# Tokens in parts of 1, 1, 2, 2 and 2 blocks of 128 instead of four parts of two blocks, in a hybrid block of recurrence, latent attention and expert lookup

### What is the reference?

```python
# x: 1024 tokens x 1024; 16 meta tokens stand ahead of them as keys and as the start of the recurrence
proj = h @ w_in                       # 4 x 1024 (recurrence), 384 + 256 + 64 (latents), 2 x 1024 (gates)
ya = hgrn2_branch(q, f, i, g) @ w_proj_hgrn    # 8 heads, S_t = diag(f_t) S_{t-1} + (1 - f_t) i_t^T, chunks of 16
yb = mla_branch(cq, ckv, kr) @ w_proj_mla      # 16 heads, causal; keys and values are projected from the latents
h = layer_norm(ALPHA * h + (sigmoid(ga) * ya + sigmoid(gb) * yb) @ w_out)

def peer_ffn(h):                      # 8 heads, 128 experts for each token
    q = h @ w_query
    s = q . sub_keys                  # 2 x 128 scores for each head
    s_top, i_top = top_k(s, 16)       # 16 x 16 candidates, the best 16 of them are the experts
    gates = softmax(best)
    a = sum_d(u_table[experts] * h)   # one row of 1024 for each token and expert
    act = gelu(a) * gates
    return sum_k(act * v_table[experts])

h = layer_norm(ALPHA * h + peer_ffn(h))
```

### Which lines change?

The parts hold 1, 1, 2, 2 and 2 blocks. `BLOCKS` gives the sizes, `FIRST` the first block of each part, and what was a constant of 256 tokens is the part's own size: the width of the products, the number of pairs of chunks, of attention items and of ranking steps. `QUOTA` has five rows now: 128 steps in each of the parts 1 and 2, 256 in each of the parts 3 and 4, and 48 for the ranking behind the last part, as before. Buffers keep the size of two blocks. In parts of one block the projections for the next attention head and the work beside the recurrence are put at twice the density.

```diff
-TOK = 256
-PARTS = SEQ // TOK
-NB = TOK // P
+BLOCKS = (1, 1, 2, 2, 2)
+PARTS = len(BLOCKS)
+FIRST = [sum(BLOCKS[:i]) for i in range(PARTS + 1)]
+PART = [i for i, n in enumerate(BLOCKS) for _ in range(n)]
+PLACE = [b for n in BLOCKS for b in range(n)]
+MAXB = max(BLOCKS)
+MAXT = MAXB * P
 NBLK = SEQ // P
 KEYS = META + SEQ
 CHUNK = 16
 PAIR = 2 * CHUNK
-NPAIR = TOK // PAIR
+MAXPAIR = MAXT // PAIR
 HG = 8
...
 STAGES = ("hgrn", "latent", "attend", "mix", "norm")
-QUOTA = {1: (44, 10, 140, 48, 14), 2: (44, 10, 142, 46, 14), 3: (44, 10, 146, 44, 12), 4: (48,)}
+QUOTA = {1: (44, 6, 56, 16, 6), 2: (40, 8, 56, 16, 8), 3: (44, 10, 144, 44, 14), 4: (44, 10, 146, 44, 12), 5: (48,)}
 SPARE = 12
...
-    return TOK * (part - 1) - SPARE + sum(QUOTA[part][:n]) + int(x * QUOTA[part][n])
+    return sum(sum(QUOTA[i]) for i in range(1, part)) - SPARE + sum(QUOTA[part][:n]) + int(x * QUOTA[part][n])
+
+
+def sizes(part):
+
+    n = BLOCKS[part]
+    return n, n * P, n * P // PAIR, FIRST[part]
+
+
+def pairs(g):
+
+    part, h = divmod(g, HG)
+    if part == PARTS:
+        return HG * SEQ // PAIR
+    return (HG * P * FIRST[part] + h * P * BLOCKS[part]) // PAIR
...
-            nk, nfull = META + TOK * (part + 1), NB * (part + 1)
+            nk, nfull = META + P * FIRST[part + 1], FIRST[part + 1]
...
-            return [(what, arg, i * 8 // len(out)) for i, (what, arg) in enumerate(out)]
+            if BLOCKS[part] == 1:
+                early = sum(what in ("qr", "qn", "kn") for what, _ in out)
+                return [(what, arg, i * 3 // early if i < early else 3) for i, (what, arg) in enumerate(out)]
+            return [(what, arg, i * 4 * BLOCKS[part] // len(out)) for i, (what, arg) in enumerate(out)]
...
-            for n in range(NB * MH):
+            for n in range(BLOCKS[part] * MH):
                 ITEMS[part, n] = []
-                tiles = list(range(NB * part + n % NB + 2))
+                tiles = list(range(FIRST[part] + n % BLOCKS[part] + 2))
...
-                    sp.dma_start(XT, a["xt"][part + 1]).then_inc(sem["xt_in"], 16)
-                    sp.wait_ge(sem["wo"], 2 * NB * (part + 1))
+                    sp.dma_start(XT[:, :, 0:P * BLOCKS[part + 1]], columns_of(part + 1)).then_inc(sem["xt_in"], 16)
+                    sp.wait_ge(sem["wo"], 2 * FIRST[part + 1])
...
-                        last = mm(wide(2)[:, TOK * j:TOK * j + TOK], wpq[j][:, kt, :], HT[:, kt, :], kt == 0, kt == KD - 1)
+                        last = mm(wide(2)[:, tok * j:tok * j + tok], wpq[j][:, kt, :], HT[:, kt, 0:tok], kt == 0, kt == KD - 1)
...
+                NB, TOK, NPAIR, first = sizes(part)
+
+                def bank(i):
+                    return bank_of(i, TOK)
...
-                                last = mm(bank(b), w[:, kt, :], XT[:, kt, :], kt == 0, kt == KD - 1)
+                                last = mm(bank(b), w[:, kt, :], XT[:, kt, 0:TOK], kt == 0, kt == KD - 1)
...
-                        for _ in range(4 if part else 2):
+                        for _ in range((32 if part else 16) // NPAIR):
...
-                        until(goal(part, "hgrn", (h + (p + 1) / 10) / HG))
+                        until(goal(part, "hgrn", (h + 0.8 * (p + 1) / NPAIR) / HG))
...
-                    product(bank(j), lambda kt: WC[j][:, kt, :], lambda kt: XT[:, kt, :]).then_inc(sem["cj"], 1)
+                    product(bank(j), lambda kt: WC[j][:, kt, :], lambda kt: XT[:, kt, 0:TOK]).then_inc(sem["cj"], 1)
...
                             last = product(wide(b)[:, TOK * z:TOK * z + TOK], lambda i: wr[:, i, z, :],
-                                           lambda i: cqn[:, i, :], QT)
+                                           lambda i: cqn[:, i, 0:TOK], QT)
...
-                    yield from wave(lambda s: dve.max(tV(s)[:, 0:8], S(s)), 2 * NB, 1, "dv", B1)
-                    yield from wave(lambda s: dve.max_index(tI(s)[:, 0:8], tV(s)[:, 0:8], S(s)), 2 * NB, 2, "dv", B1)
-                    yield from wave(lambda s: dve.match_replace(S(s), tV(s)[:, 0:8], S(s), big), 2 * NB, 3, "dv", B1)
-                    yield from wave(lambda s: dve.max(tV(s)[:, 8:16], S(s)), 2 * NB, 4, "dv", B1)
-                    yield from wave(lambda s: dve.max_index(tI(s)[:, 8:16], tV(s)[:, 8:16], S(s)), 2 * NB, 5, "dv", B1)
...
+                    yield from wave(lambda s: dve.max(tV(s)[:, 0:8], S(s)), 2 * nb, 1, "dv", B1)
+                    yield from wave(lambda s: dve.max_index(tI(s)[:, 0:8], tV(s)[:, 0:8], S(s)), 2 * nb, 2, "dv", B1)
...
-                        next(following_gates, None)
-                        rank_on(5)
-                        until(goal(part, "hgrn", (h + (p + 1) / 10) / HG))
+                        for _ in range(MAXPAIR // NPAIR):
+                            next(following_gates, None)
+                        rank_on(40 // NPAIR)
...
-                        product(bank(b), lambda kt: w[:, kt, :], lambda kt: x[:, kt, :], kn_).then_inc(sem[name], 1)
+                        product(bank(b), lambda kt: w[:, kt, :], lambda kt: x[:, kt, 0:TOK], kn_).then_inc(sem[name], 1)
...
                     B, k = divmod(n, NSEL)
-                    part = B // NB
-                    if B % NB == 0 and k % TOP == 0:
+                    part = PART[B]
+                    if PLACE[B] == 0 and k % TOP == 0:
                         pool.wait_ge(sem["eidx"], PH * part + k // TOP + 1)
                     if n >= NU:
                         pool.wait_ge(sem["udot"], n - NU + 1)
                     pool.indirect_dma_start(UR[n % NU], None, a["u"], bass.IndirectOffsetOnAxis(
-                        ap=EIDX2[part % 2][:, B % NB, k:k + 1], axis=0)).then_inc(got_u[n % NU], 16)
+                        ap=EIDX2[part % 2][:, PLACE[B], k:k + 1], axis=0)).then_inc(got_u[n % NU], 16)
                 T = q - LAG
```

More of the change, by code:

```diff
@@ L197, in build_program @@
         VR = [new(D) for _ in range(NV)]
[L198 to L202, removed]
+        HB2 = [new3(MAXB, D) for _ in range(2)]
+        EIDX2 = [new(MAXB * NSEL).bitcast(U32).rearrange("p (b k) -> p b k", b=MAXB) for _ in range(2)]
+        VIDX2 = [new(MAXB * P).bitcast(U32).rearrange("p (b t) -> p b t", b=MAXB) for _ in range(2)]
+        GATE2 = [new3(MAXB, NSEL) for _ in range(2)]
+        EF = new3(MAXB, NSEL)
         GA = [new(NSEL) for _ in range(2)]
@@ L211, in build_program @@
         BASE = top[0]
-        XT = new3(KD, TOK)
-        YH = new3(HG, TOK)
-        YM = new3(MH, TOK)
+        XT = new3(KD, MAXT)
+        YH = new3(HG, MAXT)
+        YM = new3(MH, MAXT)
         scratch = top[0]
-        at(scratch - MH * TOK)
+        at(scratch - MH * MAXT)
         wF, wG, wQ, wI = (new3(KD, P) for _ in range(4))
[L219 to L222, removed]
+        heads = [new(MAXT) for _ in range(20)]
+        sg, sg2, _, _, _, _, _, qd16, ki, ks16, qd32, ks32, isb, ksT, sc, _, y1, sqh, std, _ = heads
+        fmw = new(MAXT + 1)
+        Dpw = new(MAXPAIR)
         Spp = [new(P) for _ in range(2)]
@@ L233, in build_program @@
         attend = top[0]
-        csq = new3(QT + KVT, TOK)
-        cstd, crs, kta, ktb = (new(TOK) for _ in range(4))
+        csq = new3(QT + KVT, MAXT)
+        cstd, crs, kta, ktb = (new(MAXT) for _ in range(4))
         assert top[0] <= hgrn_end
         at(hgrn_end)
-        HT = new3(KD, TOK)
+        HT = new3(KD, MAXT)
         rank = top[0]
@@ L241, in build_program @@
         wsk = new3(2, P)
[L242 to L255, removed]
+        qT = new3(2, MAXT)
+        SS = new4(2, MAXB, P)
+        tv = new4(2, MAXB, TOP)
+        ti = new(2 * MAXB * TOP).bitcast(U32).rearrange("p (x y z) -> p x y z", x=2, y=MAXB)
+        tif = new4(MAXB, 2, TOP)
+        CA = new3(MAXB, TOP * TOP)
+        bv = new3(MAXB, TOP)
+        bs = new(MAXB * TOP).bitcast(U32).rearrange("p (x y) -> p x y", x=MAXB)
+        bs2 = new(2 * MAXB * TOP).bitcast(U32).rearrange("p (x y z) -> p x y z", x=MAXB, y=TOP)
+        bsf = new4(MAXB, TOP, 2)
+        OH = new(MAXB * TOP * 2 * TOP)
+        osum = new4(MAXB, TOP, 2)
+        ge, gd = (new3(MAXB, TOP) for _ in range(2))
+        gs, gr = new(MAXB), new(MAXB)
         WC = [wF, wG, wQ, wI, HT.rearrange("p a b -> p (a b)")[:, 0:KD * P].rearrange("p (x y) -> p x y", x=KD),
@@ L262, in build_program @@
         at(attend)
-        qn = [new(TOK) for _ in range(2)]
-        qr = [new(TOK) for _ in range(2)]
-        qra, qrb = (new(TOK) for _ in range(2))
+        qn = [new(MAXT) for _ in range(2)]
+        qr = [new(MAXT) for _ in range(2)]
+        qra, qrb = (new(MAXT) for _ in range(2))
         kn = [new(KEYS) for _ in range(2)]
@@ L272, in build_program @@
         at(scratch)
-        MIX = new3(KD, TOK)
+        MIX = new3(KD, MAXT)
         wa, wga, wgb = (new3(KD, P) for _ in range(3))
         wb = new3(MH, P)
-        sga, sgb, mm1, mm2 = (new(TOK) for _ in range(4))
-        at(scratch - MH * TOK)
+        sga, sgb, mm1, mm2 = (new(MAXT) for _ in range(4))
+        at(scratch - MH * MAXT)
         WO = [new3(KD, D // 2)]
```

(79 more changed lines are left out.)

225 lines of the change are left out of this document (120 added, 105 removed).

### Where does the old version spend its time?

One profiled execution on the slowest core, in us unless ns is written; L12 is line 12 of the kernel. 1 busy time (PEld: TensorE's weight loads), 2 busy tenths in 40 slices (PEclk: granted clock), 3 DMA queues, 4 the chain that ended last, 5 costly groups with the idle time before them and its releaser, 6 DMA issues.

```text
span 5076.9 us, 51986 instructions
## 1 busy us (share of the span) xinstructions
PE 4230.3 (83%) x19476; PEld 2594.7 (51%) x19476; DVE 2543.2 (50%) x6173; ACT 665.3 (13%) x1420; POOL 2269.8 (45%) x2052
## 2 busy tenths in 40 slices
PE   8988988878978888899989888899989755666676
PEld 6876867755446576555556576555547431000000
DVE  2522027877533488644533488655543386444420
ACT  0112011112100111111200111122210010000000
POOL 0000001135755323567655322466655345777765
PEclk9989998889999899999889899999999876566689
DMA  4311434468999766889889866788889777999998
GB/s 144 117 42 42 139 140 158 132 223 267 335 342 366 284 216 233 293 319 335 296 312 369 298 215 215 272 310 316 298 305 360 274 246 274 372 395 402 409 374 338
DMA packets 370761, 1367.54 MB, mean 269 GB/s; under 512 B 41296, under 2 KB 45648, under 8 KB 363600
## 3 DMA queue, kind: packets, MB, share of 16 engines
q0 software_dynamic: 294912, 1073.87, 58.1%
q1 hardware_dynamic: 74448, 286.15, 15.8%
q10 hardware_dynamic: 1152, 4.19, 0.2%
HBM read 1359.85 MB, written 4.19 MB: 269 GB/s over the span
## 4 chain that ended last, share of the span: by engine, by line
PE 51%; DVE 16%; POOL 13%; DMA 12%; issue 7%; ACT 2%; DVEq 0%; PEldq 0%; PEld 0%; SPq 0%; ACTq 0%; POOLq 0%
PE PS L434 50%; DMA ARENA<-in_v,ARENA 10%; POOL ARENA L1582 7%; POOL ARENA L1572 7%; DVE ARENA L1074 3%; ACT ARENA L809 1%; PE PS L725 1%; DVE ARENA L1369 1%; DMA ARENA<-in_wout 1%; DVE ARENA L1254 1%; DVE ARENA L1313 1%; DVE ARENA L1259 1%; DVE ARENA L1218 1%; DVE ARENA L1246 1%; DVE ARENA L1472 1%
## 5 line engine op out<-in xcount | busy, mean ns | idle before, releaser
L434 PE MATMUL PS<-ARENA 128*128 128x256 f32 (+7 forms) x15184 | 3459.8, 464 | 748.7 <-DMA ARENA<-in_v,ARENA 437.1
L434 PEld LDWEIGHTS PS<-ARENA 128*128 128x128 f32 (+3 forms) x15184 | 2057.0, 177 | 2017.1 <-DMA ARENA<-in_v,ARENA 1000.7
L1572 POOL DMA_INDIRECT ARENA<-in_u,ARENA x1024 | 1161.8, 1135 | 2310.8 <-DVE ARENA L1074 1238.3
L1074 DVE CUSTOM_DVE_ANT_0 ARENA<-ARENA 128x1024 f32<-128x1024 f32 x1024 | 1224.5, 1219 | 362.0 <-DMA ARENA<-in_u,ARENA 361.1
L1582 POOL DMA_INDIRECT ARENA<-in_v,ARENA x1024 | 1107.8, 1082 | 477.0 <-issue 244.3
L809 ACT ACTIVATE ARENA<-PS 128x256 f32<-128x256 f32 (+6 forms) x608 | 261.1, 442 | 2678.2 <-PE PS L434 2675.4
L1472 DVE TENSOR_REDUCE ARENA<-PS 128x1 f32<-128x144 f32 (+7 forms) x128 | 99.2, 775 | 639.2 <-PE PS L434 639.0
L434 PE MATMUL PS<-ARENA,ckvn 128*128 128x128 f32 (+1 forms) x1536 | 203.3, 281 | 9.9 <-ACT ARENA L969 9.2
L434 PE MATMUL PS<-krT,ARENA 64*128 64x512 f32 (+3 forms) x448 | 199.4, 525 | 0.0
L434 PE MATMUL PS<-ckvn,ARENA 128*128 128x512 f32 (+2 forms) x512 | 181.8, 476 | 7.0 <-ACT ARENA L809 5.9
L434 PEld LDWEIGHTS PS<-ARENA,ckvn 128*128 128x128 f32 (+1 forms) x1536 | 173.3, 179 | 21.5 <-ACT ARENA L969 11.5
(11 more groups left out here) (147 smaller groups left out, 1937.4 us busy)
## 6 DMA issues: line engine op xcount, KB each, us to landing
ARENA<-in_whg SPq DMA_DIRECT2D x144, 512.0 KB, 4.7
ARENA<-in_wmix SPq DMA_DIRECT2D x96, 512.0 KB, 6.2
ARENA<-in_wmix SPq DMA_DIRECT2D x32, 1024.0 KB, 6.2
ARENA<-in_wpq SPq DMA_DIRECT2D x64, 512.0 KB, 4.8
ARENA<-in_wh SPq DMA_DIRECT2D x64, 448.0 KB, 5.2
ARENA<-in_wout SPq DMA_DIRECT2D x8, 2048.0 KB, 10.9
ARENA<-in_u,ARENA POOLq DMA_INDIRECT x1024, 6.3
ARENA<-in_v,ARENA POOLq DMA_INDIRECT x1024, 6.4
```

The costliest lines, as they stand in the source:

```text
L434: return pe.matmul(out, lhsT, rhs, start=start, stop=stop, skip_group_check=True)
L1074: dve.tensor_tensor_reduce(UR[slot], UR[slot], HB2[B // NB % 2][:, B % NB, :], 1.0, 0.0, ALU.mult, ALU.add, GA[B % 2][:, k:k + 1]).then_in ...
L1572: pool.indirect_dma_start(UR[n % NU], None, a["u"], bass.IndirectOffsetOnAxis(ap=EIDX2[part % 2][:, B % NB, k:k + 1], axis=0)).then_inc(go ...
```

### How fast was the old version?

| | us |
|---|---|
| median of 3 runs (5047.84 to 5056.99) | 5052.49 |
| time of the profiled execution | 5078.66 |
| its span in the profile | 5076.9 |
| TensorE busy (PE) | 4230.3 (83%) |
| VectorE busy (DVE) | 2543.2 (50%) |
| GpSimd busy (POOL), all of it gather issue | 2269.8 (45%) |
| ScalarE busy (ACT) | 665.3 (13%) |
| weights loaded into TensorE (PEld, beside PE) | 2594.7 (51%) |

### What was expected?

TensorE was taken to bound the kernel up to the end of the last part's dense stages (1710 us), with later stages left as they are. The terms 87 + 28 + 50 - 40 gave +125 us: 5175 us, range 5105 to 5245.

### Did it help?

The kernel now needs 0.62% more time.

| | before | after |
|---|---|---|
| median, 15 runs of each | 5047.39 us | 5078.03 us |
| ratio, 95% interval | | 1.0062 [1.0040, 1.0084] |
| span of the profiled execution | 5076.9 us | 5076.2 us |

A forecast was written before the change was run, and what follows sets the result against it.

The forecast's parts named there:

- the price of narrow products: Dense work of the first 256 tokens, issued 128 wide: two narrow records cost 0.055 us more than a wide one, +87 us.
- Keys and values once more: One more part projects keys and values for all heads again, over 144 keys: +28 us.
- Idle time of one more norm stage and latent stage: Stretch up to 1710 us: about 17 us idle in the norm stage, perhaps 33 for latent stage and chains; +50 us.
- Given back by thinner gathers and shorter ranking: Second and third part: ranking half as long, gathers spread thinner over attention and mix; perhaps 40 us come back.
- The tail as it is: After the last part's dense stages: the tail starts with the same number of gather steps still to do, so no gather leaves it.
- The rival: Up to 1710 us, thinner gathers remove nearly all waiting and narrow products hide their cost: end about 5000 us; faster 0.08.

### Why was the prediction wrong?

The direction was right, the size four times too large: +125 us was forecast, the median rose by 31 (5047.39 to 5078.03 us, ratio 1.0062), outside the range of 5105 to 5245 us.

**What makes the kernel slower.** An extra part of dense stages costs 64 us by itself: with the expert lookup left out of both kernels they took 3551.19 and 3615.3 us. In the traces of that pair 36 us of it are busy TensorE time and 29 us are idle time. Most of the busy time is the key and value projections, which are made once more for all 16 heads; their groups grew by 32 us. With the lookup beside it about half of the 64 us comes back, and 31 us remain (20 to 42 by the interval).

**The step that failed: the price of narrow products.** The prediction held that two products of 128 columns cost 0.055 us a record more than one of 256 (a float32 product is two records in the trace), so +87 us for 1584 records. With only the width changed in part 0, 1328 records, that part grew by 8.2 us with the halves alternating and by 10.3 us in the order of the changed kernel, and the kernel's time did not move measurably (ratios 1.0007 and 1.0004). Against the shortest trace of that part with wide products, 598.4 us, it is 13.5. That is 0.006 to 0.010 us a record, or 10 to 16 us for 1584. The error lay in the choice of rows. The wide price, 0.219 us, was read in the mix stage (gates and output projections), where nothing breaks the row of products. The narrow one, 0.137 us, was read in the value projections of the attention stage, which come in chains of eight records. Inside such a chain another record adds 0.11 us, as in the mix stage; the first chain takes 1.05 us for eight because its last record counts in full, 0.28 us, and 17.6/128 spreads these ends over the records. A lower clock adds to it (0.92 in the attention stage, from 306 to 523 us, and 0.99 in the mix stage). In the mix stage itself the changed kernel's narrow record costs 73.94/640 = 0.116 us, and with only the width changed 145.42/1280 = 0.114. The weight loads, 128 columns for 128 columns of product, hide beside the products (145.23 us of loads in the same window as 145.42 us of products). The Trainium skill, "TensorE: Matmul & The Clock Gate", Back-to-back issue gap, gives for an isolated product at full clock 134 cycles for 128 columns and 262 for 256, a ratio for two halves of 1.02; these traces have 1.04 (145.42 against 139.93 us), which agrees nearly, and the measured ratio is the one that counts. Part 2 of that page, What happens when you issue a matmul, says that the next weights are loaded while a product runs, which the overlap in this trace bears out.

**Keys and values once more, +28 us.** Right: the groups of these projections grew by 32 us in the pair without the lookup, by 24.5 us in the whole kernel (203.3 + 181.8 to 219.4 + 190.2 us).

**Idle time of one more norm stage and latent stage, +50 us.** The norm stage was about right: a norm stage of one block had TensorE busy 17.6 of 35.1 us, 17.5 idle, against the 17 that were put in for it. The further 33 us for the latent stage and for chains under shorter products were a guess and too many; the idle time of the first four blocks rose by 29 us in all (128.3 to 157.6 us without the lookup).

**Given back by thinner gathers and shorter ranking, -40 us.** The size was right, 64 us without the lookup and 31 with it, 33 less, but it came about in another way than was said, and that it agrees is partly luck. By the traces most of it lies ahead of the norm stage behind block 5. Up to there the new division costs 63 us without the lookup (2358.0 against 2295.1 us). With it, the changed kernel took 2749.0 us and four traces with equal parts 2707.6 to 2727.3 (in two of them part 0 had narrow products), so +22 to +41, although 14 of these are the first recurrence, which has no lookup beside it and ran at a lower clock in that trace (0.84 against 0.96). What the lookup adds to the first four blocks shows how. In latent, attention and mix it fell from 118.5 to 39.8 us: the v products (TensorE's weighted sums of the gathered v rows) dropped from 105.6 us with their waiting (376 records) to 57.5 us (400 records, 80 of them in the recurrence), with 158 gather steps in these stages instead of 198. In the recurrences and norm stages behind part 0 it rose from 29.3 to 80.5 us, since they now carry 90 gather steps (44 + 6 + 40) instead of 44. Of the v products the prediction counted only the waiting as gain, 28.5 us here; that the products themselves take less where no row is late (0.144 us a record against 0.205) was not in it, and neither was the rise in the recurrences. How much the shorter ranking gives was not tried.

**The tail as it is.** Not contradicted: its time (with the last norm stage) was 1086 and 1087 us in two traces with the new division, and 1088, 1099, 1109 and 1109 in four with four equal parts. Whether the new division shortens it by part of that difference stays open. So does whether the shifted quotas shorten the part of blocks 4 and 5 (1120 us, against 1134 to 1147 in five other traces); it carries six gather steps fewer, and with the old quotas put back it took 1134.1 us, while the kernel's ratio of 1.0086 [1.0053, 1.0119] does not set that run apart from 1.0062 [1.0040, 1.0084].

**The rival.** A faster end, near 5000 us, was to come if gathers and narrow products hid nearly everything. The narrow width did hide most of its cost. The other half failed: the waiting for v rows went, but the lookup's cost moved into the recurrences, and the repeated projections and one more norm stage stayed, in a stretch in which TensorE was already 88% busy. The tail has the same gather steps as before, so no gain was to be had there.

### What carries over to other kernels?

Before you price a change of shape with two rows, look whether both come from unbroken runs of products at one clock. Here a row of short chains was 0.02 us a record dearer than an unbroken run of the same shape, and over the 3168 narrow records that stand for 1584 wide ones this was most of the predicted 87 us. Halving the moving width of a float32 product from 256 to 128 columns cost 4% of the product time of an unbroken stage here (6% in the changed kernel, where DMA was 78% busy beside it), so the cost of finer parts lay in the work and the idle time repeated for each part (keys and values, norm stages). A finer first part that takes no work out of the tail has to earn its repeated work where it stands; here it earned about half.

### What did the runs show of the hardware that was not expected?

The v products use 32 columns of weights each, and four consecutive ones lie in four different strips. A record lasts 0.62 us, yet their busy time was 0.144 us a record when none waited (45.0/320 and 12.5/80 us together), so about four ran at a time. It was 0.205 us with 28.5 us of waiting among 376, about three at a time at nearly the same clock (0.95 against 0.97 where most of the first ones stand). In the tail it was 0.344 us, where 1664 records took 571.7 us busy and 326.1 us of waiting; there a record lasts 0.82 us at a clock of 0.72, so part of this is the clock, and 2.4 run at a time. The Trainium skill, "TensorEngine Tiling (Array Packing)", When to Use Tiling under Performance Considerations, gives a factor of four for products of up to 32 weight columns; these numbers fit it, and suggest that the gain is lost in part when the partners come late. No run changed the lateness alone, so this is argued from the traces.

The first recurrence with 128 tokens, the same instructions each time, took 110.8, 125.0 and 134.6 us in three traces, at a mean granted clock of 0.96, 0.84 and 0.78. These are means over stretches at both levels, 1.2 and 2.4 GHz: in the changed kernel three slices of 10 us from 80 to 110 us stand at 1.00, and the one from 130 to 140 us at 0.50, though TensorE was busy in all of the slices ahead of it (9.05 us of 10 or more). The window of the changed kernel with the gather steps behind block 3 put back, which are no steps of this stage:

```profile
64.40:199.00 134.60, 122.12 (x737) 111.78 (x735) 63.06 (x201) 30.13 (x55) 0.00 (x0) 0.78 0.50 165
```

With the lookup left out the same stage had 98.42 us of products in 110.80 at 0.96; here it is 122.12 in 134.60.

With 256 tokens it took 200 to 202 us at 0.95 or 0.96 in five traces, in two of them with its projections issued 128 wide. What tips it with 128 tokens was not tried; up to 24 us are at stake, nearly the size of the result.
